# A mixture-of-experts stage: expert rows scattered into a table in memory, or gathered pair by pair by a list of token numbers

### What is the reference?

```python
g_idx = argmax(xt @ w_rg + b_rg)                   # one of 4 groups
top_v, top_i = top_k(e_logits of that group, 2)    # 2 of its 8 experts
gate = p_g * softmax(top_v)
...
def block_ffn(args):
    tok, e = args
    xb = xt[tok]
    hb = silu(xb @ w1[e]) * (xb @ w3[e])
    return hb @ w2[e]
...
y = einsum('nk,nkd->nd', gate, y_assign)
```

### Which lines change?

The table of inputs now holds the 512 normed tokens in their own order (`normed_rows`), written by four plain stores from the SP queue. No zeros are written to it. VectorE builds, with eleven operations (`slots_dve`), two sets of 0-1 matrices: which place inside its pair a row has (`at_slot`), and which pair it belongs to, times the token's number plus one (`in_pair`). TensorE multiplies the two (`slots_pe`, eight products of 24 columns that add up), and VectorE takes one away and turns the result into integers (`tokens_dve`). So column m of `tok_of` is the list of the 128 token numbers of pair m; an empty place gets token 0. GpSimd issues one indirect load of 128 rows for each pair (`fetch_rows`), 16 in all, each as soon as the pair's buffer is free. The eight stores of zeros to the tail of `expert_rows` remain, behind chunks 10 to 17. The blocks beyond the 33rd are taken in pairs too; none of them runs here.

```diff
-            blocks_to_zero = [(xs, n) for n in range(NROWS // P)] + [(obuf, n) for n in range(NE * BL // P, NROWS // P)]
+            blocks_to_zero = [(obuf, n) for n in range(NE * BL // P, NROWS // P)]
...
-                dve.tensor_copy(rowu[:, :], rowi).then_inc(m_row, 1)
...
+            def slots_dve(dve, ch):
+
+                wide = [P, 2 * NT, P]
+                magic = 1.5 * 2.0 ** 23
+                dve.wait_ge(m_sc, 16 * NT)
+                ch.mark(dve.tensor_reduce(slot_at, tri[:, :], AX, ALU.add))
+                ch(dve.tensor_scalar(pair_no, rowi, 1.0 / P, -0.5 + 0.5 / P, ALU.mult, ALU.add))
+                ch(dve.tensor_scalar(pair_no, pair_no, magic, magic, ALU.add, ALU.subtract))
+                ch(dve.scalar_tensor_tensor(out=slot_no, in0=pair_no, scalar=-float(P), in1=rowi,
+                                            op0=ALU.mult, op1=ALU.add))
+                ch(dve.tensor_scalar(slot_no, slot_no, 1.0, None, ALU.add))
+                ch.mark(dve.tensor_tensor(OB.rearrange("p (a s) -> p a s", s=P),
+                                          rank1[:, :].rearrange("p (o s) -> p o s", o=1).to_broadcast(wide),
+                                          b3(slot_no, P), ALU.is_equal))
+                ch.mark(dve.tensor_tensor(in_pair, eidx[:, 0:NPAIR].rearrange("p (o s) -> p o s", o=1
+                                                                             ).to_broadcast([P, 2 * NT, NPAIR]),
+                                          b3(pair_no, NPAIR), ALU.is_equal))
+                ch(dve.scalar_tensor_tensor(out=tok_no, in0=eidx[:, 0:NT], scalar=float(P),
+                                            in1=slot_at.to_broadcast([P, NT]), op0=ALU.mult, op1=ALU.subtract))
+                ch(dve.tensor_scalar(tok_no, tok_no, P + 1.0, None, ALU.add))
+                for k in range(2):
+                    v = in_pair[:, NT * k:NT * k + NT, :]
+                    m = dve.tensor_tensor(v, v, b3(tok_no, NPAIR), ALU.mult)
+                    m.then_inc(m_tb, 1)
+
+            def slots_pe(pe):
+                pe.wait_ge(m_tb, 2)
+                pe.wait_ge(m_done, 1)
+                for i in range(2 * NT):
+                    m = pe.matmul(ps[:, 0, 0:NPAIR], at_slot[i], in_pair[:, i, :], start=(i == 0), stop=(i == 2 * NT - 1))
+                m.then_inc(m_tp, 1)
+
+            def tokens_dve(dve, ch):
+
+                dve.wait_ge(m_tp, 1)
+                ch(dve.tensor_scalar(free_at, ps[:, 0, 0:NPAIR], -1.0, 0.0, ALU.add, ALU.max))
+                dve.tensor_copy(tok_of[:, :], free_at).then_inc(m_tt, 1)
+
+            def fetch_rows(po, m):
+
+                if m >= 2:
+                    po.wait_ge(m_gt, 2 * (m - 1))
+                po.indirect_dma_start(
+                    out=XR[m % 2], out_offset=None, in_=xs,
+                    in_offset=bass.IndirectOffsetOnAxis(ap=tok_of[:, m:m + 1], axis=0)).then_inc(m_xr[m % 2], 16)
+
             def ex_po(po, ch):
                 norm.root_po(po)
-                for t in range(NT):
-                    po.wait_ge(m_xn, t + 1)
-                po.wait_ge(m_row, 1)
                 po.wait_ge(zeroed, 16 * len(blocks_to_zero))
-                for k in range(2):
-                    for t in range(NT):
-                        po.indirect_dma_start(
-                            out=xs, out_offset=bass.IndirectOffsetOnAxis(ap=rowu[:, k * NT + t:k * NT + t + 1], axis=0),
-                            in_=xn[:, t, :], in_offset=None).then_inc(m_sc, 16)
-                    po.memset(em[:, k:k + 1], 0.0).then_inc(m_is, 1)
+                po.wait_ge(m_sc, 16 * NT)
+                po.wait_ge(m_tt, 1)
+                for m in range(1, NB // 2 + 1):
+                    fetch_rows(po, m)
...
                     up(pe, 1, 1, half)
+                slots_pe(pe)
                 down(pe, 0)
...
-                act.wait_ge(m_sc, 16 * 2 * NT)
+                act.wait_ge(m_sc, 16 * NT)
...
                 cols_low(dve, 0)
-                dve.wait_ge(m_is, 1)
                 split_low(dve, 2)
                 split_low(dve, 3)
-                dve.wait_ge(m_is, 2)
                 gate_sum(dve, 0)
                 split_low(dve, 4)
-                dve.wait_ge(m_sc, 16 * 2 * NT)
+                dve.wait_ge(m_sc, 16 * NT)
                 dve.memset(HB[BL:P, :], 0.0).then_inc(m_hz, 1)
                 gated(dve, 0)
-                for p in range(5, 9):
-                    split_low(dve, p)
+                split_low(dve, 5)
+                split_low(dve, 6)
+                slots_dve(dve, ch)
+                split_low(dve, 7)
+                split_low(dve, 8)
                 gate_sum(dve, 1)
+                tokens_dve(dve, ch)
...
-                sp.wait_ge(m_sc, 16 * 2 * NT)
-                sp.wait_ge(m_gt, 2)
-                load_rows(1, P, P)
+                for t in range(NT):
+                    sp.wait_ge(m_xn, t + 1)
+                    sp.dma_start(xs[t * P:t * P + P, :], xn[:, t, :]).then_inc(m_sc, 16)
                 for i in range(NR, 7):
                     load(i, order[i][0])
-                load_rows(2, 2 * P, P)
```

More of the change, by code:

```diff
@@ L170, in bass_two_blocks_kernel @@
         orow = actT[:, :, :].rearrange("p (t a) s -> p t (a s)", t=NT)
-        free = (nc.sbuf_bytes_remaining // 4 - 16) // 64 * 64
+        free = (nc.sbuf_bytes_remaining // 4 - 40) // 64 * 64
         sb("arena", [P, free])
@@ L262, in bass_two_blocks_kernel @@
             obuf = nc.dram_tensor("expert_rows", [NROWS, D], F32, kind="Internal").ap()
-            xs = nc.dram_tensor("expert_inputs", [NROWS, D], F32, kind="Internal").ap()
+            xs = nc.dram_tensor("normed_rows", [S, D], F32, kind="Internal").ap()
         counts = {}
@@ L2466, in bass_two_blocks_kernel @@
             first_rank = early_work(3904, NT, 2)
-            rowu = sb("rowu", [P, 2 * NT], U32)
+            NPAIR = NROWS // P
+            tok_of = sb("tok_of", [P, NPAIR], U32)
+            at_slot = [OB[:, i * P:i * P + P] for i in range(2 * NT)]
+            in_pair = moe(5632, 2 * NT, NPAIR)
             rowg = sb("rowg", [P, 2 * NT], U32)
@@ L2474, in bass_two_blocks_kernel @@
             m_lt, m_lg, m_as, m_rk, m_e1, m_e2 = (sem(n) for n in ("m_lt", "m_lg", "m_as", "m_rk", "m_e1", "m_e2"))
-            m_xt, m_id, m_is, m_sel = (sem(n) for n in ("m_xt", "m_id", "m_is", "m_sel"))
+            m_xt, m_id, m_sel = (sem(n) for n in ("m_xt", "m_id", "m_sel"))
+            m_tb, m_tp, m_tt = sem("m_tb"), sem("m_tp"), sem("m_tt")
             y_tr, y_ev, m_lr, m_bc, m_sl = (sem(n) for n in ("y_tr", "y_ev", "m_lr", "m_bc", "m_sl"))
             m_fr, m_fe = sem("m_fr"), sem("m_fe")
-            m_xn, m_row, m_done, m_sc = sem("m_xn"), sem("m_row"), sem("m_done"), sem("m_sc")
+            m_xn, m_done, m_sc = sem("m_xn"), sem("m_done"), sem("m_sc")
             m_xr = [sem("m_xr0"), sem("m_xr1")]
@@ L3181, in load @@
                     sp.dma_start(raw_matrix(i), src).then_inc(w_raw[i % NR], 16)
-                def load_rows(m, first_row, rows):
-                    if m >= 2:
-                        sp.wait_ge(m_gt, 2 * (m - 1))
-                    sp.dma_start(XR[m % 2][0:rows, :], xs[first_row:first_row + rows, :]).then_inc(m_xr[m % 2], 16)
                 sp.wait_ge(w_lo, chunks[-1][3])
@@ L3203, in _ @@
                     n, kind = order[i]
-                    m = n // 2 + 1
-                    if kind == 0 and n % 2 == 0 and m <= NE // 2:
-                        load_rows(m, m * P, P if m < NE // 2 else BL)
                     load(i, n if n < NE else spare)
```

19 lines of the change are left out of this document (12 added, 7 removed).

### What did one profiled run look like?

One profiled execution on the slowest core, in us unless ns is written; L12 is line 12 of the kernel. 1 busy time (PEld: TensorE's weight loads), 2 busy tenths in 40 slices (PEclk: granted clock), 3 DMA queues, 4 the chain that ended last, 5 costly groups with the idle time before them and its releaser, 6 DMA issues.

```text
span 2584.3 us, 28536 instructions
## 1 busy us (share of the span) xinstructions
PE 2490.0 (96%) x11214; PEld 1941.6 (75%) x11214; DVE 1400.2 (54%) x1995; ACT 1159.2 (45%) x1585; POOL 112.9 (4%) x163
## 2 busy tenths in 40 slices
PE   7999999999999999999999999998999899999997
PEld 6867888888877787888887868887888556666663
DVE  5578544244434754434447463445445767777775
ACT  4378332222344753222233243333244667777763
POOL 0111000000041000000000000000000100000001
PEclk9979999999998999999999999999999999999998
DMA  4300333423531022233232213221232899999995
GB/s 149 130 1 2 114 110 100 165 86 111 172 120 45 1 82 93 86 107 99 67 112 98 98 66 106 102 78 66 98 101 111 352 425 424 423 427 430 429 416 210
DMA packets 147201, 414.07 MB, mean 160 GB/s; under 512 B 10651, under 2 KB 75318, under 8 KB 134262
## 3 DMA queue, kind: packets, MB, share of 16 engines
q1 hardware_dynamic: 141078, 391.17, 39.8%
q0 software_dynamic: 3296, 12.58, 1.3%
q10 hardware_dynamic: 2688, 8.42, 0.8%
HBM read 380.70 MB, written 31.46 MB: 159 GB/s over the span
## 4 chain that ended last, share of the span: by engine, by line
PE 80%; DVE 8%; DMA 5%; ACT 4%; issue 2%; ACTq 0%; POOL 0%; POOLq 0%; DVEq 0%
PE ps L321 20%; PE ps L323 20%; PE ps L322 20%; PE ps L2801 6%; DMA area<-in_w 4%; DVE area L2697 2%; PE ps L2739 2%; PE ps L2741 2%; PE ps L1003 1%; PE ps L1979 1%; PE ps L1686 1%; PE ps L969 1%; PE ps L1659 1%; PE ps L2128 1%; DVE actT_parts L2726 1%
## 5 line engine op out<-in xcount | busy, mean ns | idle before, releaser
L323 PE MATMUL ps<-area,area 128*128 128x512 f32 (+2 forms) x1712 | 660.9, 386 | 0.0
L346 DVE TENSOR_TENSOR area<-area,area 128x2048 fp32r<-128x2048 f32 (+4 forms) x161 | 341.1, 2119 | 554.2 <-ACT area L340 554.2
L340 ACT ACTIVATE area<-area 128x2048 fp32r<-128x2048 f32 (+4 forms) x161 | 284.3, 1766 | 556.2 <-PE ps L323 551.5
L322 PE MATMUL ps<-area,area 128*128 128x512 f32 (+3 forms) x1368 | 526.5, 385 | 0.0
L321 PE MATMUL ps<-actT_parts,area 128*128 128x512 f32 (+1 forms) x984 | 386.5, 393 | 7.7 <-DVE area L346 3.4
L322 PE MATMUL ps<-actT_parts,area 128*128 128x512 f32 (+1 forms) x984 | 383.7, 390 | 0.0
L323 PEld LDWEIGHTS ps<-area,area 128*128 128x128 f32 (+1 forms) x1712 | 321.5, 188 | 66.1
L2697 DVE TENSOR_TENSOR area<-area,area 128x2048 fp32r<-128x2048 f32 x132 | 299.7, 2284 | 19.5 <-ACT area L2692 19.3
L322 PEld LDWEIGHTS ps<-area,area 128*128 128x128 f32 x1368 | 259.0, 189 | 49.6
L321 PE MATMUL ps<-area,area 128*128 128x512 f32 (+2 forms) x728 | 278.0, 382 | 5.2 <-DVE area L744 5.2
L2692 ACT ACTIVATE area<-area 128x2048 fp32r<-128x2048 f32 x132 | 250.9, 1906 | 17.0 <-DMA area<-in_w 16.0
(11 more groups left out here) (373 smaller groups left out, 2718.8 us busy)
## 6 DMA issues: line engine op xcount, KB each, us to landing
area<-in_w SPq DMA_DIRECT2D x99, 2048.0 KB, 12.8
area<-in_w_in SPq DMA_DIRECT2D x16, 2048.0 KB, 7.7
area<-in_l_w_gate SPq DMA_DIRECT2D x22, 1024.0 KB, 5.1
area<-in_l_w_up SPq DMA_DIRECT2D x22, 1024.0 KB, 7.7
area<-in_l_w_in SPq DMA_DIRECT2D x9, 2048.0 KB, 8.2
expert_inputs<-maskz SPq DMA_DIRECT2D x24, 512.0 KB, 8.4
area<-in_l_w_down SPq DMA_DIRECT2D x8, 1536.0 KB, 6.8
area<-in_l_w_down SPq DMA_DIRECT2D x8, 1280.0 KB, 6.2
```

The lines of the kernel that those rows point to most:

```text
L322: pe.matmul(dst(r), a.l, b.h, start=False, stop=False)
L323: m = pe.matmul(dst(r), a.h, b.l, start=False, stop=end)
L340: eng.activation(w.h, raw, ACT.Copy).then_inc(w_hi, 1)
L346: dve.tensor_tensor(w.l, raw, w.high_f, ALU.subtract).then_inc(w_lo, 1)
```

### What were the times without the change?

| | us |
|---|---|
| median of 3 runs | 2584.43 |
| lowest and highest run | 2582.87, 2584.63 |
| the profiled execution | 2586.01 |
| its span, first to last instruction | 2584.3 |

### Did it help?

The kernel needs nearly the same time, 0.24% more.

The changed kernel takes 2588.52 us, the median of 20 runs (2585.02 to 2607.11); the kernel before took 2584.12 beside it (one of its 20 runs took 10738.76, the others 2579.10 to 2591.61). The ratio, taken over the runs and not as the quotient of the two medians (1.0017), is 1.0024, with a 95% interval of 1.0013 to 1.0036: about 0.24% slower, on the edge of what a measurement can tell, where I had said +0.07%. The time lies inside the range, but the sum behind it was wrong in one large term.

The account below looks back on a forecast made before the run. It took TensorE's down products, weight loads and VectorE's low halves to bound the early expert stage, then full DMA engines. Terms 1.0 + 0.6 + 0.3 = +1.9 us gave 2586.3 us (+0.07%), range 2579 to 2591.

Parts of the forecast that it names:

- L5 and L6 land early and the hole moves: Loads of block 2's first weights leave early, near 2016; the DMA engines still run dry later, so the gap moves.
- The zero writes: Removing 24 zero stores, 290 to 722 us: taken as 0; as a rival, up to 29 us faster, 4 in 100.
- `down(0)` ends at 2050.05 + 4.9 = 2054.95: Block 0's down product on TensorE was to end 4.9 us later, for the list's operations and products.
- first term: The list's work ahead of block 0's down product makes weight load L9 land later: +1.0 us.
- L9: Expert weight load refilling the slot of block 0's down product; predicted to land at 2062.75, 7.8 us after issue.
- L11: Expert weight load from which the stream runs at DMA pace; predicted to be issued about 2062.5 and land at 2074.4.
- the backlog of the DMA engines: Early expert stage: 4.1 us of lag in issuing L11 was to be hidden by loads already waiting.
- Third term: Sixteen gathers on GpSimd's queue cost slightly more per megabyte than the row loads: +0.3 us, bounds 0 to +3.9.
- second: The last gather moves 128 rows where the last row load had 64: +0.6 us, in the full DMA regime.
- gathers cost more per byte: Rival, slower: gathers cost 2.81 us/MB throughout; +5.5 us, 2590; 9 in 100.
- Gather 1 late: Rival, slower: the first gather lands late, at 2065, holding TensorE's turn of pair 1; +7.8 us, 2592; 8 in 100.
- The stream starts sooner: Rival, faster: less early traffic lets the weight stream start sooner, -7.5 us, in sum -6.6, 2578; 9 in 100.

Follow-up runs that it names:

- e1: The changed kernel run once more with no edit; 2588.13 us, ratio 1.0022 to the kernel before.
- e8: The changed kernel with the list made early and the 24 zero stores kept, into a table nobody reads; 2580.02 us, ratio 0.9988.
- e5: The changed kernel with VectorE's list operations right behind the router, TensorE's eight products still ahead of block 0's down product; 2583.04 us, ratio 0.9995.
- e3: The changed kernel with seven unread products filling TensorE's gap ahead of the last quarter of block 1's first products; 2588.94 us, ratio 1.0025.
- e9: The changed kernel with three unread products in TensorE's gap ahead of the last quarter of block 1's first products; 2585.01 us, ratio 1.0009.
- e6: The changed kernel with the list made early but unused, and sixteen plain loads of neighbouring rows instead of gathers; 2580.50 us, ratio 0.9985.
- e2: The changed kernel with the list made early: VectorE's operations behind the router, TensorE's products before block 1's first products; 2578.63 us, ratio 0.9979.
- e11: The same kernel as e2, run again with no edit on another chip; 2583.33 us, ratio 0.9995.
- e12: As e2, with three and two unread products filling TensorE's two longest gaps ahead of block 2; 2579.78 us, ratio 0.9994.
- e7: As e2, but an empty place reads the token with its own place number instead of token 0; 2583.27 us, ratio 1.0001.
- e4: The kernel before, with the list's operations and products added at the change's places, result unused, no gathers; 2588.36 us, ratio 1.0020.
- e10: The changed kernel with the list's VectorE operations moved one line, behind the low half of piece 7; 2585.96 us, ratio 1.0007.

### Why the prediction came out as it did

The forecast was +1.9 us in the profiled execution; the stage measured +5.85 (e1: +5.60), the medians +4.4, the ratio 0.24%, which is 6.2 us. Step by step, on the clock of the profile before (that of after less 6.65):

**Right.** L5 goes out 18.15 us behind the norm, which is 2016.0; L5 and L6 land early and the hole moves: in the windows above 49 GB/s from 2050 to 2052 after, and none from 2058 to 2060. The zero writes are worth 0, as far as e8 can tell. The eleven operations cost 3.14 us where I had 3.7. The eight products cost 1.71 at full clock (e5) where I had 1.2. The list's own work is thus 4.85, against 4.9; that these agree is luck, since one price was 0.6 too high and the other 0.5 too low.

**The step that failed** is "`down(0)` ends at 2050.05 + 4.9 = 2054.95". It ended at 2060.09, +10.04. The sum took the list's part on VectorE at the durations of the earlier trace rows and its products between the two of the earlier trace rows, nearer the first, which ran at a clock of 1.00 (the second ran at 0.50 from 2007.7 to 2009.5, which the prediction doesn't mention), and it left the product behind them at its old 6.88 us. But a gap of 3.06 us a few us behind one of 3.47 let the clock go to 0.50. By the chain, the quarter product ahead of the list took 2.81 us (2051.01 to 2053.82) where it takes 1.83 at full clock (e3), the list's products 3.24 instead of 1.71, the down product 9.69 instead of 6.88: 0.98 + 1.53 + 2.81 = 5.3 us that the sum doesn't have, and 4.85 + 5.3 = 10.15. In e9, where the clock stays up at this place, block 0 is 4.3 us sooner; of the 1.0 missing to 5.3, 0.9 is that its fillers end at 2049.02, 47.45 behind the norm, where that quarter product begins at 46.54 in the change (2051.01): they began late, behind an earlier dip. I had looked at the new wait on VectorE and at what is queued behind it, and priced TensorE as if an engine that waits loses nothing but the wait. The Trainium skill, TensorE: Matmul & The Clock Gate, section "HAM oscillation — how this bites in real kernels", has a like case: a kernel that waits for a transfer between bursts of products is throttled in the wait, and its next burst starts slow. The trace agrees, with waits for VectorE in place of a transfer (0.50 behind the gaps); the prediction did not weigh it.

**The second error, smaller,** is in the first term: L9 lands 7.8 us after its issue, hence L11 with it. With the down product ended at 2060.09 that puts L9 at 2067.9 instead of 2061.7, and L11 with it +6.2; L11 was +7.4 (2087.44 - 2004.47 = 82.97, before 2073.39 - 1997.82 = 75.57), at 2080.8 where the prediction has 2074.4. The landing of L9 in the change, issued at 2066.77:

```profile
DMA to landing us min/median/max: 8.7/8.7/8.7
```

That is 0.9 more than 7.8, and L11 landed 11.9 us behind L9 where it was 11.4 before. What held L9 isn't shown. The two first gathers, 1.05 MB that the sum leaves out, can't be it: they had landed at 2064.1 and 2066.9. Where nothing slows TensorE they do meet L9: in e3 the second gather landed 3.0 us after L9's issue, L9 took 12.4 us, and L11 landed 23.2 us behind the down product instead of 20.7. Those 2.5 us are about what 1.05 MB take at 0.426, but that these bytes are the cause is only argued; no run took them alone.

**What was hidden.** Of 10.05 us at block 0, 7.39 are left at block 2, so 2.7 were hidden; the prediction had 4.1 for the backlog of the DMA engines, and how much of the 2.7 is that backlog isn't shown. Another 1.2 come back between block 2 and block 30 and 0.3 behind it, which leaves the 5.85.

**The gathers.** Third term +0.3, second +0.6. (Sixteen gathers are 8.39 MB, not the prediction's 8.65; its +0.3 stays, its upper bound becomes 3.8.) In the full stream after, 2100 to 2500 us (packets, MB, share of the engines):

```profile
q1 hardware_dynamic: 10777, 156.91, 92.3%
q0 software_dynamic: 1872, 6.82, 4.2%
```

400 us x 4.2% / 6.82 is 2.46 us per MB, and 2.35 for the loads: 0.11 x 8.39 MB is +0.9 by the engines' time, in the bounds 0 to 3.8. In the time neither term is seen: block 2 to block 30 takes 446.4 in the change, 447.6 before, a difference inside the spread of 445.1 to 448.1. Rival "gathers cost more per byte" falls with e6.

**The other rivals.** "Gather 1 late": gathers 1 and 2 of the change were issued at

```profile
2058.35 2.31 POOL L2720 DMA_INDIRECT area<-normed_rows,tok_of  x1 [52.56 <-DVE tok_of L2714]
2060.97 1.76 POOL L2720 DMA_INDIRECT area<-normed_rows,tok_of  x1 [0.30 <-issue]
2067.90 0.94 POOL L2720 DMA_INDIRECT area<-normed_rows,tok_of  x1 [5.17 <-PE ps L2756]
```

Gather 1 landed 5.7 us behind its issue (I had 4.6), at 2064.1, and the turn came at 2066.74: it held nothing. But the margin came with the slow clock: at full clock the turn waited 0.34 (e3), 0.81 (e5) and 0.29 us (e9). "The stream starts sooner" was real, and smaller than I gave it: with the list out of the way, block 2 comes up to 2.36 us sooner (e2; 0.38 later in e11, the same kernel with its clock down), not 7.5. The time ended inside the range because the range reached to rivals that didn't happen; none of them is the mechanism that did. That is luck, not a forecast that held.

**What is best.** Moving the list to the front gets back what the change lost: e2, e8, e11 and e12 are at 0.9979 to 0.9995 of the kernel before, e5 and e7 at 0.9995 and 1.0001. Whether they beat it isn't settled: of these six only the interval of e8 (0.9979 to 0.9997) lies clear of 1, and together they show a gain of under 0.1%.

### What carries over to other kernels?

Work put into an engine that TensorE waits for is priced twice: by the wait, and by what TensorE does slowly behind it; here 3.1 us on VectorE and 1.7 on TensorE became 10 at block 0, of which 5.9 are left at the end. Look for gaps that lie close ahead of a new one, and put small serial work where its consumer isn't waiting yet: the same eleven operations 20 us earlier cost nothing. And a saving in bytes is worth only what the stretch lacks: 12.6 MB of stores went for nothing, since TensorE set the pace there.

### What did the runs show of the hardware?

The fall of the clock isn't settled by the program alone. e2 and e11 are one kernel with the same gaps of 3.17 and 2.24 us; one profiled stage has the clock at 1.00, the other at 0.54 to 0.60 behind the first gap and at 0.50 behind the second, 2.7 us later at block 2. All four profiles with the list at its place in the change or one line behind it and no filler (after, e1, e4, e10) show 0.50 behind the gap ahead of the list's products. A reading of 2 or 3 us from one profile needs a look at the clock first.

The executions differ ahead of any of these gaps, in the clock at the start of the stage. From 16 to 18 us behind the norm it was 0.75 to 0.79 in after, e1 to e5 and e10, 0.84 in before, and 0.87 or 0.88 in e6 to e9, e11 and e12. In after, before, e1 to e5 and e10 it didn't fall behind the first gap, of 3.2 to 3.5 us; in e6 to e9 and e11 it did; in e12, where that gap was filled, it didn't. e2, e11 and e12:

```profile
2008.99:2010.99 2.00, 2.00 (x5) 0.76 1.04 424
...
2017.62:2019.62 2.00, 2.00 (x5) 0.87 1.01 414
...
2009.51:2011.51 2.00, 2.00 (x5) 0.87 1.02 416
```

Why the two go together isn't shown. But it makes e12 stronger evidence for the filler than e12 against e2 alone, and it is a caution on e9, which was profiled in the other kind of execution than the change; e3 was in the same kind.

An indirect load's instruction on GpSimd can be stretched far beyond the 2.24 us of the earlier trace rows. In e2, while VectorE ran six low halves almost without a break (2029.64 to 2043.91):

```profile
2029.73 12.44 POOL L2720 DMA_INDIRECT area<-normed_rows,tok_of  x1 [0.30 <-issue]
2046.51 0.94 POOL L2720 DMA_INDIRECT area<-normed_rows,tok_of  x1 [4.33 <-PE ps L2756]
```

It cost nothing, since pair 2 wasn't wanted yet. In front of the first gather the same stretch would hold the turn of pair 1; no run has that.
